# A first dense visit in two pieces of six matmuls, with other steps of a pair between them

## The chip, the cores and the metric

One Trainium2 chip; the program runs on 8 cores, four on each of two dies, each with its own tokens and no exchange between them. The metric is the device time of the slowest core in microseconds, as a median of runs. The engines of a core are TensorE (PE; its weight loads are shown apart as PEld), VectorE (DVE), ScalarE (ACT), GpSimd (POOL) and SyncE (SP, which issues DMAs). Each works through its own queue in order; they meet in semaphores.

## The reference

One layer of a streaming encoder, in float32, for a prompt of 2048 tokens and a sample of 32, model width 1024:

```python
h = rmsnorm(x, norm1_g)
proj = h @ w_in                       # q, k, v | r, k, v, decay, iclr, gate of RWKV-7 | merge gates
att = swa_prompt(q, k, v, attn_sinks)             # sliding window of 128, chunks of 64
rw, S_new, shift_new = rwkv7_mix(p_rw, shift0, S0, ...)
x = x + (sum over branches of sigmoid(gate) * (branch @ w_branch)) @ w_out
h2 = rmsnorm(x, norm2_g)
x = x + (silu(h2 @ w_ffn_gate) * (h2 @ w_ffn_up)) @ w_ffn_down
```

Inside rwkv7_mix each token is mixed with the one before it (token shift: p + (prev - p) * mu), and the state of a head (64 x 64) is changed token by token:

```python
sa = einsum('bhij,bhj->bhi', S, -kk_t)
S = S * w_t + sa (x) (kk_t * a_t) + v_t (x) k_t
o_t = einsum('bhij,bhj->bhi', S, r_t)
```

## The kernel before

Each core owns 256 tokens of the prompt. To have the state at their start it also computes, for the 1792 tokens before them (the prefix), the part of the layer that the state needs: the norm, nine projected planes of 128 features, and the recurrence. The prefix is cut into 7 blocks of 256 tokens (plus a halo of 4 for the token shift) for the dense work, and into pairs of chunks (128 tokens) for the recurrence: pairs 0 to 13 are prefix, 14 and 15 are the core's own, 16 is the sample.

**Dense work.** A plane of a block is a product of 128 x 1024 weights with 1024 x 260 inputs, both split into a rounded high part and a rest (hh and hl, pw_hi and pw_lo): 8 slices of the contraction times 3 products, 24 matmuls into one bank of PSUM. It is a `Tile`, and is done in two halves of four slices (12 matmuls), each of which I call a visit; `FILL` gives the visits their places. A block has 9 planes and so 18 visits, nine in each of two pairs: in the first pair of a block both halves of planes 0 to 3 and the first of plane 4, in the second pair the second half of plane 4 and the planes 5 to 8. Block b >= 2 is done in the pairs 2b-3 and 2b-2, block 1 within pair 0, block 0 ahead of it. When a plane is complete, ScalarE copies it out of its bank with a scale (line 1196), and VectorE adds the shifted product (the correction, line 1580); only then is the bank free. Two banks alternate over the tiles in order of their tags; a norm's single product ms (line 786) is a tile too. In the second pair of a block, ms of a later block stands between planes 4 and 5.

**The recurrence.** Per pair, `elementwise` makes decays, keys and their turned forms from the planes, `inverse` inverts the 64 x 64 triangle of each chunk in levels of packed 32 x 32 products, and `chain` carries the state on. They run staggered: in the window of pair p lie the inverse of p, the elementwise part of p+1 and the chain of p-1. At the front of a window TensorE has

- u (`packed_blocks`, line 901): blocks of the products of a_ and b_ (low rank, 64 deep), into banks 3 and 4,
- lk (`to_tokens`, line 864), into the other halves of banks 3 and 4; VectorE's first cuts, x1, uo and lk (lines 1797, 1790), wait for lk,
- kb0 (`turned`, line 872): keys turned into bank 5, which ScalarE copies out (line 1295),
- za of pair p+1 (line 923): the lora products; its second half goes into bank 5, so it waits for that copy,
- tv and kb1 (line 872): turned values and keys; tv waits for VectorE's lk,
- as0 of pair p-1 (line 1057), then l1 (line 880), the first level of the inverse; it waits for VectorE's copy of the values. Behind l1 VectorE turns the result (y2) and ScalarE copies it (x2), and l2 waits for both.

On VectorE the addition to rhs (line 1864), the decay scans (lines 1735 and 1743, of za's result by way of ScalarE) and y2 (line 1807) follow.

**The order** on each engine is written by `run`: every part of the work is a generator that yields a tag (a planned time) ahead of each step, and `run` takes the step with the lowest tag. A pair's window is 44 units (`TP`), or 11 hops of 4 (`HOP`); the tags within a window are given in hops (`it`, `et` and `ct` for inverse, elementwise and chain). So tags set the order of each queue, and semaphores the waits. A visit has a tag on TensorE (in `product`), and its plane's evacuation has tags on ScalarE and VectorE that are worked out from the tile's `end` (in `dense_out`): `x.end` for the copy, `x.end + 0.4` for the correction. Before, plane 4 ends at 0.775 hops of the second pair; the scans have 1.6, y2 has 2.05.

The lines that the steps ahead touch are these:

Of the kernel before, what the change touches and what calls it, by code (L numbers as in the profile page):

```python
# [19 lines left out]
XB = HALO + BT  # L20
NSC = NS // CORES
XF = CH + OWN + NSC + NS
# [12 lines left out]
PRE_PLANES = 9  # L35
# [1 line left out]
NA = NRW + 6  # L37
DOWN = (8, 8, 6)

FILL = ((0.4, 2.4, 3.6, 4.6, 5.8, 6.6, 7.6, 8.6, 9.5), (0.4, 2.4, 3.6, 4.6, 5.8, 6.6, 7.6, 8.6, 9.5))  # L40

FIRST_FILL = tuple(1.4 + 0.53 * i for i in range(2 * PRE_PLANES))
EVEN = tuple(0.35 + 11 / 14 * i for i in range(14))
# [33 lines left out]
TP = 44.0  # L77
HOP = TP / 11
# [10 lines left out]
def base(p):  # L89
    return 3 * TP + 20.0 + p * TP  # L90
# [6 lines left out]
def side(c, h):  # L97

    return c ^ h // 4


def slot(c, h):

    return 4 * (h % 2) + 2 * c + h // 2 % 2
# [101 lines left out]
class Tile:  # L206


    def __init__(self, key, tag, n, parts, mid=None):
        self.key, self.tag, self.n, self.parts = key, tag, n, parts  # L210
        self.mid = tag + 1.4 if mid is None else mid
        self.end = tag + 0.5 if key[0] in ("sc", "vt", "tr", "pv") else self.mid + 2.8 * (len(parts) - 1) + 1.5 if key[0] not in ("Ba", "Br") else tag + 1.45


class Plan:


    def __init__(self):
        tiles = []

        def add(key, tag, n, parts):
            tiles.append(Tile(key, tag, n, parts))

        def halves(key, tags, n, parts):
            first = next(tags)
            tiles.append(Tile(key, first, n, parts, next(tags)))

        for b in range(NBLK):  # L230
            t0 = base(2 * b) - 3 * TP
            add(("ms", b), 0.5 if b == 0 else t0 - TP + (4.32 if b == 2 else 1.0) * HOP, XB, [None])
            tags = iter([t0 + TP * k + HOP * s for k in range(2) for s in FILL[k]] if b != 1 else [base(0) + HOP * s for s in FIRST_FILL])
            for i in range(PRE_PLANES):
                halves(("P", b, i), tags, XB, [None])
        t0 = base(PRE_PAIRS) - 3 * TP
        self.t_own = t0
        add(("ms", "F"), t0 - TP + 1.0 * HOP, XF, [None])
        tags = iter([t0 + TP * k + HOP * s for k, row in enumerate(OWN_FILL) for s in row])
        for i in range(NRW):  # L240
            halves(("A", i), tags, XA, [(U_A + i, range(KD))])
        for i in range(NRW, NA):
            halves(("A", i), tags, MT if i < NRW + 4 else XF, [(U_A + i, range(KD))])
        for n, (a, kv) in enumerate(ATT):
            t, i = t0 + TP * (3 + n // 2), n % 2
            for kind in ("sc", "vt", "tr", "pv"):
                if kind != "vt":
                    tiles.append(Tile((kind, a, kv), t + HOP * UNIT_FILL[kind][i], 512, [None]))
                elif kv == 0:
                    tiles.append(Tile((kind, a), t + HOP * UNIT_FILL[kind][i], 512, [None]))  # L250
        tags = iter([t0 + TP * (3 + n) + HOP * s for n, row in enumerate((*GATE_FILL, LAST_FILL)) for s in row])
        for i in range(2 * KD):
            halves(("G", i), tags, MT, [(U_G + i, range(KD))])
        self.t_b = t = base(NPAIRS) + 10.1 * HOP

        for d in range(KD):
            add(("Ba", d), base(NPAIRS) + HOP * BRANCH_FILL[d], MT, [(U_B + d // 2, range(4 * (d % 2), 4 * (d % 2) + 4))])
            add(("Br", d), t, MT, [(U_B + KD // 2 + d // 2, range(4 * (d % 2), 4 * (d % 2) + 4))])
            t += 1.5
        t = t + 3.0  # L260
        for d in range(KD):
            add(("W", d), t, MT, [(U_W + d, range(KD))])
            t += 3.0
        t = t + 1.0
        add(("ms", "2"), t + 2.97, MT, [None])
        for j in range(NFF):
            add(("Fg", j), t, MT, [(U_F + 2 * j, range(KD))])
            add(("Fu", j), t + 3.0, MT, [(U_F + 2 * j + 1, range(KD))])
            t += 6.0
        t = t + 3.0  # L270
        u = NU
        for d in range(KD):
            parts = []
            for n in DOWN:
                parts.append((u, range(n)))
                u += 1
            add(("D", d), t, MT, parts)
            t += 8.4
        self.units = u
        t = t + 3.0  # L280
        add(("ms", "3"), t, MT, [None])
        tiles.sort(key=lambda x: x.tag)
        self.tiles, self.by, self.freed = tiles, {x.key: x for x in tiles}, {}
        self.done, self.unit_end = {}, {}
        quanta, count, last = 0, {"A": 0, "V": 0}, {}
        first_late = min(i for i, x in enumerate(tiles) if x.tag >= self.t_b)
        for i, x in enumerate(tiles):

            late = x.tag >= self.t_b
            x.bank = LATE[(i - first_late) % len(LATE)] if late else i % 2  # L290
            x.before, last[x.bank] = last.get(x.bank), x
            for m, part in enumerate(x.parts):
                quanta += 1
                if part:
                    self.unit_end[part[0]] = quanta
            self.done[x.key] = quanta
            e = "A" if x.key[0] in ("G", "sc", "vt", "tr", "pv") or x.key in (("ms", "2"), ("ms", "3")) else "V"
            count[e] += 1
            self.freed[x.key] = e, count[e]
        self.before_full = self.done["P", NBLK - 1, PRE_PLANES - 1]  # L300
        self.lead_read = self.done["P", NBLK - 1, 5]
# [5 lines left out]
def hybrid_layer(nc, xpre, xfull, w, w_down, col, mats, masks, lora_in, kv_cache, st_in, shift_in,  # L307
                 y, st_p, st_s, shift, kv_own, kv_s):
    plan = Plan()
    with ExitStack() as ctx:  # L310
# [221 lines left out]
        def it(p, part):  # L532
            return base(p) + part * HOP
# [187 lines left out]
        def _(pe):  # L721
# [40 lines left out]
            def product():  # L762
                for x in plan.tiles:
                    kind, b, n = x.key[0], x.bank, x.n
# [3 lines left out]
                    if kind == "ms":  # L768
# [11 lines left out]
                        else:  # L780
                            i = NORMS.index(which)
# [9 lines left out]
                    for m, part in enumerate(x.parts):  # L791
# [35 lines left out]
                        for i, k in enumerate(ks):  # L827
                            if x.key == ("W", 0):
                                if k < KD - 2:
                                    pe.wait_ge(m_lo, k + 1)  # L830
                                else:
                                    pe.wait_ge(m_lo_dve, k + 3 - KD)
                            if x.key == ("Fg", 0):
                                pe.wait_ge(r_lo, k + 1)
                            if i == 4 and len(ks) > 4:
                                yield x.mid + 2.8 * m
                                if kind == "P" and x.key[2] == 0:
                                    pe.wait_ge(n_lo, 2 * x.key[1] + 2)
                            if part:
                                hi, lo = (t[unit_buf[u]][:, 128 * k:128 * k + 128] for t in (wh, wl))  # L840
                            else:
                                hi, lo = (t[:, x.key[2], 128 * k:128 * k + 128] for t in (pw_hi, pw_lo))
                            kk_ = k + first
                            starts = m == 0 and i == 0
                            stops = m == len(x.parts) - 1 and i == len(ks) - 1
                            for a, (wt, mov) in enumerate(((hi, mv[0]), (hi, mv[1]), (lo, mv[0]))):
                                mm = pe.matmul(PS[:, b, 0:n], wt, mov[:, kk_, c0:c0 + n],  # L847
                                               start=starts and a == 0, stop=stops and a == 2)
                            if kind == "P" and x.key[2] == PRE_PLANES - 1 and i == 3:
                                mm.then_inc(p_mid, 1)  # L850
# [42 lines left out]
            def packed_blocks(banks, lhs, rhs_, quarters):  # L893


                for j in range(4):
                    for par in (0, 1):
                        for q, k, m in quarters:
                            c = side(q // 2, 2 * j)
                            at = 32 * (slot(c, 2 * j + par) % 4)  # L900
                            mm = pe.matmul(PS[quarter(q), banks[par], at:at + 32],  # L901
                                           tokens_of(lhs, c, half(par), j, 32 * k, 32), tokens_of(rhs_, c, half(par), j, 32 * m, 32),
                                           start=True, stop=True)
                return mm
# [39 lines left out]
            def inverse():  # L944
                b3, b4, b5 = B_I
                for p in PAIRS:
# [6 lines left out]
                        pe.wait_ge(iA, I_A.at(p - 1, "e"))  # L953
                    step("u")
                    packed_blocks((b3, b4), b_, a_, [(q, q % 2, q % 2) for q in range(4)]).then_inc(iT, 1)
                    step("lk")
                    to_tokens(256, lambda c, h: past(h), 4, k_, a_).then_inc(iT, 1)
                    step("kb0")
# [1133 lines left out]
```

## Time and profile before

| | |
|---|---|
| median of 3 runs | 961.5 us (959.39 to 961.67) |
| the profiled execution | 959.66 us, its span 957.9 us, slowest of 8 cores (949.2 to 957.9) |
| TensorE (PE) | 894.3 us busy, 93% |
| weight loads (PEld) | 816.9 us, 85% |
| VectorE (DVE) | 630.3 us, 66% |
| ScalarE (ACT) | 518.3 us, 54% |
| GpSimd (POOL) | 256.7 us, 27% |

The span is that of the slowest core, core 5, from its first instruction to its last. Matmuls are pipelined: their starts are measured, their ends are modelled, so the distance from one start to the next says more than the busy time does. In a timeline a line gives the start and the length in us, the engine, the line of the program, the operation, what it writes and reads, the shape, how many instructions were merged, and in brackets how long the engine had been idle before it and what released it. In a table by stage a line gives the stretch, its length, the busy time of PE, PEld, DVE, ACT and POOL with their instructions, the granted clock of TensorE as a share of 2.4 GHz, the share of the DMA engines and GB/s. The window of a pair begins where u starts, at 107.6 (pair 1), 137.7, 168.7, 202.8, 233.8, 264.4, 296.1, 327.0, 358.0, 389.6 (pair 10) and 421.5 us (pair 11): pairs 1, 3, 5, 7 and 9 are first pairs of a block, 2, 4, 6, 8 and 10 second ones.

### The profile page before, as it was taken

To read this page: it belongs to the slowest core of one execution; us is meant where nothing else is said; L and a number is where in the kernel's file an instruction comes from. 1 tells how busy PE (TensorE), PEld (TensorE's weight loads), DVE (VectorE), ACT (ScalarE), POOL (GpSimd) and SP (SyncE) were. 2 spreads that over 40 slices of the span, in tenths; PEclk is the share of its full clock that TensorE was granted. 3 is DMA by queue.
4 is the path that set the end of the run, shared out by engine and by line. 5 is a ranking of instruction groups with operands and counts; after the bars stand their busy time and mean duration, and the time that the engine had idled before them with its cause. 6 is when DMAs were issued, how large, how long until landed. Compare 5 with 4: busy or idle time off the path is not lost.

```text
span 957.9 us, 38142 instructions; the slowest of 8 cores (949.2 to 957.9 us)
## 1 busy us (share of the span) xinstructions
PE 894.3 (93%) x17379; PEld 816.9 (85%) x17379; DVE 630.3 (66%) x1139; ACT 518.3 (54%) x934; POOL 256.7 (27%) x247
## 2 busy tenths in 40 slices
PE   7888999999999999999999988888799999999996
PEld 6777898788888988888998877767699999999996
DVE  6665667567666676687667666575458767777443
ACT  4644555645656555756666464555455655554441
POOL 0120213231223132223213140300002155555432
PEclk9999999999999999999999998899999999999999
DMA  9210100100101001102332321110148556555661
GB/s 263 76 45 4 47 4 3 48 4 4 49 4 48 3 4 65 45 30 91 95 102 79 110 61 47 53 68 28 47 134 273 173 179 195 178 179 183 181 179 51
DMA packets 30160, 82.13 MB, mean 86 GB/s; under 512 B 3504, under 2 KB 12592, under 8 KB 29872
## 3 DMA queue, kind: packets, MB, share of 16 engines
q1 hardware_dynamic: 29856, 79.43, 26.7%
q8 instruction: 137, 2.24, 0.9%
q10 hardware_dynamic: 144, 0.27, 0.1%
q14 instruction: 23, 0.19, 0.1%
HBM read 77.98 MB, written 1.80 MB: 83 GB/s over the span
## 4 chain that ended last, share of the span: by engine, by line
PE 73%; DVE 12%; ACT 7%; DMA 4%; issue 3%; SPq 0%; DVEq 0%; ACTq 0%
PE PS L847 49%; PE PS L880 5%; PE PS L890 3%; PE PS L872 2%; PE PS L1068 2%; ACT L1129 2%; DMA xr<-xpre 2%; PE PS L901 1%; DVE wl L1549 1%; PE PS L1057 1%; PE PS L1076 1%; ACT nn L1240 1%; PE PS L923 1%; DMA pw_raw<-w 1%; ACT wh L1152 1%
## 5 line engine op out<-in xcount | busy, mean ns | idle before, releaser
L1152 ACT ACTIVATE wh<-raw 128x1024 fp32r<-128x1024 f32 (+1 forms) x120 | 125.1, 1043 | 93.4 <-PE PS L847 90.3
L847 PE MATMUL PS<-hh,pw_hi 128*128 128x260 f32 x504 | 158.4, 314 | 9.1 <-DVE rw L1580 7.0
L847 PE MATMUL PS<-hh,pw_lo 128*128 128x260 f32 x504 | 143.6, 285 | 0.3 <-issue 0.2
L847 PE MATMUL PS<-hl,pw_hi 128*128 128x260 f32 x504 | 143.7, 285 | 0.0
L1549 DVE TENSOR_TENSOR wl<-raw,wh 128x1024 fp32r<-128x1024 f32 (+1 forms) x86 | 107.6, 1252 | 37.3 <-ACT wh L1152 37.0
L847 PEld LDWEIGHTS PS<-hh,pw_hi 128*128 128x128 f32 x504 | 96.2, 191 | 18.5 <-DVE rw L1580 8.3
L847 PE MATMUL PS<-hhf,wh 128*128 128x260 f32 (+2 forms) x288 | 95.9, 333 | 5.9 <-DVE wl L1549 4.1
L847 PE MATMUL PS<-h2h,wh 128*128 128x260 f32 x352 | 99.5, 283 | 1.4 <-DVE h2l L1714 1.4
L847 PE MATMUL PS<-h2h,wl 128*128 128x260 f32 x352 | 99.5, 283 | 0.0
L847 PE MATMUL PS<-h2l,wh 128*128 128x260 f32 x352 | 99.4, 282 | 0.0
L847 PEld LDWEIGHTS PS<-hl,pw_hi 128*128 128x128 f32 x504 | 96.2, 191 | 3.3 <-issue 3.3
L847 PEld LDWEIGHTS PS<-hh,pw_lo 128*128 128x128 f32 x504 | 96.3, 191 | 0.3 <-issue 0.3
L1512 POOL TENSOR_TENSOR wl<-raw,wh 128x1024 fp32r<-128x1024 f32 (+1 forms) x34 | 79.3, 2331 | 59.7 <-ACT wh L1152 59.7
L1504 POOL TENSOR_SCALAR tt<-pair,parity 128x256 f32<-128x256 f32 x34 | 33.3, 989 | 220.4 <-DVE pair L1802 220.4
L847 PE MATMUL PS<-hlf,wh 128*128 128x260 f32 (+2 forms) x288 | 86.0, 299 | 0.0
L847 PE MATMUL PS<-hhf,wl 128*128 128x260 f32 (+2 forms) x288 | 85.8, 298 | 0.0
L1129 ACT ACT_TABLE_LOAD x43 | 55.2, 1283 | 36.0 <-DVE nn L1747 30.1
L847 PEld LDWEIGHTS PS<-h2h,wh 128*128 128x128 f32 x352 | 66.1, 188 | 1.7 <-DVE h2l L1714 1.6
L1580 DVE SCALAR_TENSOR_TENSOR rw<-PS,cst,rw 128x256 f32<-128x256 f32 x63 | 30.4, 482 | 55.8 <-ACT rw L1196 55.6
L847 PEld LDWEIGHTS PS<-hhf,wh 128*128 128x128 f32 x288 | 56.4, 196 | 11.8 <-ACT gates L1226 4.5
L847 PEld LDWEIGHTS PS<-h2h,wl 128*128 128x128 f32 x352 | 66.3, 188 | 0.0
L847 PEld LDWEIGHTS PS<-h2l,wh 128*128 128x128 f32 x352 | 66.1, 188 | 0.0
(258 smaller groups left out, 2220.5 us busy)
## 6 DMA issues: line engine op xcount, KB each, us to landing
raw<-w SPq DMA_DIRECT2D x96, 512.0 KB, 4.0
raw<-w_down SPq DMA_DIRECT2D x16, 512.0 KB, 4.1
xr<-xpre SPq DMA_DIRECT2D x7, 1040.0 KB, 7.3
pw_raw<-w SPq DMA_DIRECT2D x9, 512.0 KB, 13.4
raw<-w_down SPq DMA_DIRECT2D x8, 384.0 KB, 3.5
xff<-xfull SPq DMA_DIRECT2D x1, 1424.0 KB, 6.9
xres<-xfull SPq DMA_DIRECT2D x1, 1040.0 KB, 7.2
y<-xres SPq DMA_DIRECT2D x2, 390.0 KB, 2.7
```

The lines of the kernel that those rows point to most:

```text
L847: mm = pe.matmul(PS[:, b, 0:n], wt, mov[:, kk_, c0:c0 + n], start=starts and a == 0, stop=stops and a == 2)
L872: mm = pe.transpose(PS[:, b, 128 * j:128 * j + 128], planes_(j), mat[:, M_ID])
L880: mm = pe.matmul(PS[quarter(q), b, 32 * h:32 * h + 32], lhs[quarter(q), h, :], rhs_[quarter(q), h, :], start=True, stop=True)
L890: mm = pe.matmul(out[quarter(q), :, h, :], lhs[quarter(q), h, :], pair[quarter(q), :, h, :], start=True, stop=True)
L901: mm = pe.matmul(PS[quarter(q), banks[par], at:at + 32], tokens_of(lhs, c, half(par), j, 32 * k, 32), tokens_of(rhs_, c, half(par), j, 32 ...
L1068: mm = pe.matmul(PS[half(1 - c), (B_RHS, B_UP)[h // 4], CH * n:CH * n + CH], tt[i][half(r), s, :], rhs[half(r), s, :], start=True, stop=True)
L1129: act.preload_act_table_set(name)
L1152: act.activation(wh[i][:, 0:n], raw[raw_buf[u]][:, 0:n], ACT.Copy).then_inc(hi_done, 1)
L1504: pool.tensor_scalar(tt[p % 2][:, :, 32 * k:32 * k + 32], s1[:, 0], parity[:, k:k + 1], None, ALU.mult).then_inc(iG, 1)
L1512: pool.tensor_tensor(wl[i][:, 0:n], raw[raw_buf[u]][:, 0:n], wh[i][:, 0:n], ALU.subtract).then_inc(lo_done["G"], 1)
L1549: dve.tensor_tensor(wl[i][:, 0:n], raw[raw_buf[u]][:, 0:n], wh[i][:, 0:n], ALU.subtract).then_inc(lo_done["V"], 1)
L1580: return dve.scalar_tensor_tensor(out=out, in0=prev, scalar=cst[:, C_MU + i:C_MU + i + 1], in1=out, op0=ALU.mult, op1=ALU.add)
```

## The change

The first visit of each of the pairs 1 to 10 gets the tag 0.05 instead of 0.4, and is cut: behind two of its four slices (six matmuls) a second tag, 1.6, is yielded. In a first pair that is plane 0's first half (`split[2]`), in a second pair plane 4's second half (`split[6]`), whose `end` moves with it: to 1.8 hops. The inverse yields a tag of 0.1 between u and lk. So the first six matmuls come between u and lk, and lk, kb0, za, tv, kb1 and as0 follow, then the second six, then l1. ms has the tag 1.75 instead of 1.0 (that of block 2 stays at 4.32). Block 0 has the same tags, without an inverse beside it; block 1 is left as it was. No instruction is added but for the pieces' order.

```diff
-FILL = ((0.4, 2.4, 3.6, 4.6, 5.8, 6.6, 7.6, 8.6, 9.5), (0.4, 2.4, 3.6, 4.6, 5.8, 6.6, 7.6, 8.6, 9.5))
+SPLIT = 0.05, 1.6
+FILL = ((SPLIT[0], 2.4, 3.6, 4.6, 5.8, 6.6, 7.6, 8.6, 9.5), (SPLIT[0], 2.4, 3.6, 4.6, 5.8, 6.6, 7.6, 8.6, 9.5))
...
         self.mid = tag + 1.4 if mid is None else mid
+        self.split = {}
...
             tiles.append(Tile(key, first, n, parts, next(tags)))
+            if key[0] == "P" and key[1] != 1:
+                x = tiles[-1]
+                later = (SPLIT[1] - SPLIT[0]) * HOP
+                if key[2] == 0:
+                    x.split[2] = x.tag + later
+                elif key[2] == PRE_PLANES // 2:
+                    x.split[6] = x.mid + later
+                    x.end = x.mid + later + 0.8
...
-            add(("ms", b), 0.5 if b == 0 else t0 - TP + (4.32 if b == 2 else 1.0) * HOP, XB, [None])
+            add(("ms", b), 0.5 if b == 0 else t0 - TP + (4.32 if b == 2 else 1.75) * HOP, XB, [None])
...
-        add(("ms", "F"), t0 - TP + 1.0 * HOP, XF, [None])
+        add(("ms", "F"), t0 - TP + 1.75 * HOP, XF, [None])
...
+                            if i in x.split:
+                                yield x.split[i]
...
                     packed_blocks((b3, b4), b_, a_, [(q, q % 2, q % 2) for q in range(4)]).then_inc(iT, 1)
+                    yield it(p, 0.1)
                     step("lk")
```

## Rows read from the trace of the kernel before

**Rows 1.** The page's chain of waits, shares of the span by engine

```profile
PE 73%; DVE 12%; ACT 7%; DMA 4%; issue 3%; SPq 0%; DVEq 0%; ACTq 0%
```

**Rows 2.** Table by stage: two pairs, and the front of pair 11

```profile
168.70:202.80 34.10, 31.82 (x846) 28.04 (x842) 20.64 (x43) 20.04 (x38) 7.80 (x10) 0.95 0.12 35
202.80:233.80 31.00, 30.53 (x853) 27.07 (x845) 21.75 (x47) 16.61 (x37) 7.98 (x10) 1.00 0.01 3
...
421.50:426.00 4.50, 2.66 (x105) 2.37 (x106) 4.47 (x6) 4.47 (x6) 0.73 (x1) 1.00 0.37 120
```

**Rows 3.** TensorE's timeline, front of a second pair (pair 6)

```profile
264.41 0.76 PE L901 MATMUL PS<-at,bk 64*32 64x32 f32 x64
265.09 0.69 PE L864 MATMUL PS<-at,bk 64*64 64x64 f32 x32
265.72 0.66 PE L872 MATMUL PS<-mat,bk 128*128 128x128 f32 x4
266.13 0.37 PE L847 MATMUL PS<-hh,pw_hi 128*128 128x260 f32 x1
266.34 0.28 PE L847 MATMUL PS<-hl,pw_hi 128*128 128x260 f32 x1
...
267.54 0.28 PE L847 MATMUL PS<-hh,pw_lo 128*128 128x260 f32 x1
267.75 1.16 PE L923 MATMUL PS<-rw,lora 64*128 64x128 f32 x16
268.84 0.71 PE L786 MATMUL PS<-sq,mat 128*128 128x260 f32 x2
269.38 0.60 PE L872 MATMUL PS<-mat,rw 128*128 128x128 f32 x4
...
270.35 0.46 PE L1057 MATMUL PS<-st,at 64*64 64x64 f32 x16
270.88 0.74 PE L880 MATMUL PS<-pack,pack 32*32 32x32 f32 x64
271.56 0.39 PE L847 MATMUL PS<-hh,pw_hi 128*128 128x260 f32 x1
```

**Rows 4.** TensorE's timeline in a first pair (pair 5): front, and a later visit

```profile
237.44 1.16 PE L923 MATMUL PS<-rw,lora 64*128 64x128 f32 x16 [0.25 <-ACT kb L1295]
238.94 0.66 PE L872 MATMUL PS<-mat,rw 128*128 128x128 f32 x4 [0.33 <-DVE lk L1790]
...
250.94 0.46 PE L1057 MATMUL PS<-st,at 64*64 64x64 f32 x16
251.34 0.39 PE L847 MATMUL PS<-hh,pw_hi 128*128 128x260 f32 x1
```

**Rows 5.** ScalarE's timeline: kb0's copies in pairs 5 and 6, plane 4's copy

```profile
236.72 0.58 ACT L1295 ACTIVATE kb<-PS 128x512 f32<-128x512 f32 x1
...
266.47 0.60 ACT L1295 ACTIVATE kb<-PS 128x512 f32<-128x512 f32 x1 [1.33 <-PE PS L872]
267.86 0.47 ACT L1196 ACTIVATE rw<-PS,omu 128x256 f32<-128x256 f32 x1 [0.79 <-PE PS L847]
```

**Rows 6.** VectorE's timeline: lk in pair 5, the front of pair 6

```profile
238.20 0.68 DVE L1790 TENSOR_TENSOR lk<-PS,mask 128x512 f32<-128x512 f32 x1
...
266.53 0.68 DVE L1790 TENSOR_TENSOR lk<-PS,mask 128x512 f32<-128x512 f32 x1
...
268.37 0.48 DVE L1580 SCALAR_TENSOR_TENSOR rw<-PS,cst,rw 128x256 f32<-128x256 f32 x1 [0.81 <-ACT rw L1196]
...
270.88 0.42 DVE L1864 TENSOR_TENSOR rhs<-rhs,PS 128x256 f32<-128x256 f32 x1
271.22 0.42 DVE L1735 TENSOR_SCALAR zz__79<-zz__79 128x512 f32<-128x512 f32 x1
271.67 1.37 DVE L1743 TENSOR_TENSOR_SCAN cc__80<-scanm,zz__79 128x128 f32<-128x128 f32 x4
```

**Rows 7.** TensorE's timeline, block 0: the start of plane 5

```profile
41.97 0.39 PE L847 MATMUL PS<-hh,pw_hi 128*128 128x260 f32 x1 [0.71 <-DVE rw L1580]
```

## The prediction

> **What bounds the kernel now.** I read the chain of waits first: the reader is to see that most of it is TensorE [rows 1]. Then the table by stage: in the prefix pairs TensorE is busy nearly all the time, 30.53 of 31.0 us in the pair that begins at 202.8 [rows 2]. So in these pairs what TensorE executes, in the order in which it stands in its queue, is the time; a step that is moved costs nothing by itself, but every wait that the new order makes is paid in full, since nothing behind it in the queue can start. The third view is TensorE's timeline at the front of a pair, with its starts: in a second pair of a block there is no gap from 264.41 to 271.56 [rows 3]; in a first pair there are two small ones, 0.25 us ahead of the lora products (released by ScalarE's copy of kb0) and 0.33 us ahead of the turned values (released by VectorE's lk) [rows 4]. The last views are ScalarE's and VectorE's timelines of the same stretches, to see how near those releases lie [rows 5, 6].
>
> **The change part by part.** The first visit (twelve matmuls) of pairs 1 to 10 stood between kb0 and the lora products za. Now six of it stand between u and lk, and six between as0 and the inverse's l1. There are five first pairs (visit: the first half of plane 0) and five second pairs (second half of plane 4, whose result is then complete); the norm's product ms is moved in each second pair from ahead of the turned values to behind the second six. The same is done in block 0, ahead of pair 0's inverse, where only plane 4's visit has other steps between its pieces. In pair 0 and from pair 11 on nothing has a tag between 0.0 and 0.1 hops, so the order there is the old one. No DMA is moved.
>
> *What a piece costs.* Twelve matmuls take 266.13 to 267.75 = 1.62 us: 0.21 from the first start to the second, 0.12 each after that (266.34 to 267.54 for ten), 0.21 from the last to what follows [rows 3]. Six: 0.21 + 4 x 0.12 + 0.21 = 0.90. The halving as such adds 0.18 a pair where TensorE does not wait.
>
> The Trainium skill ("TensorE: Matmul & The Clock Gate", Part 2: What happens when you issue a matmul) says that weight loads are pulled ahead of running matmuls. By that rule a second start would be hidden, six would cost 6 x 0.12 = 0.72, and the sum below would be 10 x 0.18 = 1.8 us less; the 0.21 at each end in this trace speaks against it, and I go by the rows.
>
> *The cover that is gone.* za writes into the bank that kb0 filled, so it waits for ScalarE's copy of kb0. Until now 1.62 us of visit lay between the two; now nothing does. From kb0's start to the copy's it is 265.72 to 266.47 = 0.75, the copy takes 0.60 [rows 3, 5], and from its end to za 237.30 to 237.44 = 0.14 [rows 4, 5]: za comes 1.49 us after kb0's start, where kb0 alone holds TensorE for 0.41. Behind za in the queue stand the turned values, kb1, as0 and l1; all are late with it. VectorE's lk is not next: it starts when lk is through, so 0.90 later than now, and would end at 267.21 + 0.90 = 268.11 in the second pair [rows 6], ahead of the values that wait for it.
>
> *A second pair, from u.* u 0.68, six 0.90, lk 0.63, kb0 to za 1.49, za 1.09, values and kb1 0.97: as0 starts 5.76 us after u, instead of 5.94 (270.35 - 264.41) [rows 3]. Then as0 0.40 (250.94 to 251.34, as ahead of any visit) [rows 4], six 0.90, ms 0.54: l1 at 7.60 instead of 6.47, and the next visit, plane 5, could start 0.68 later at 8.28, instead of 7.15 (271.56) [rows 3]. It cannot. Banks alternate and ms stands between planes 4 and 5, so plane 5 takes plane 4's bank and waits for VectorE's correction of plane 4. Until now that ran at 268.37 to 268.85 [rows 6], 2.7 us ahead of need. Now plane 4 ends with the second six, and its correction has a tag (1.9 hops) behind the decay scans (1.6). VectorE's path from as0: 0.53 to the rhs addition, 0.34 and 0.45 to the scans, 1.37 for them, 0.48 for the correction [rows 3, 6], and 0.06 to TensorE (238.88 to 238.94) [rows 4, 6]: 5.76 + 3.23 = 8.99. ScalarE's part of the evacuation (0.47 us, starting some 0.3 after the last matmul [rows 3, 5]) is done before the scans are. So plane 5 waits 0.7 us more and starts at 8.99 instead of 7.15: **1.84 us late**. The copy of ms stands behind the correction and ahead of the next turn on VectorE; with 0.4 us each that is done over a microsecond before plane 5's matmuls are, so it costs nothing; were the visit not there, it would be 0.4.
>
> *A first pair.* It begins at 233.8 [rows 2]. kb0 would now start at 233.8 + 0.68 + 0.90 + 0.63 = 236.01 and its copy 0.75 later at 236.76; it started at 236.72 anyway, behind other ScalarE work [rows 5]. So za stays at about 237.44, and the values stay at 238.94, as lk on VectorE (which ends at 238.88) does not move [rows 4, 6]. The twelve matmuls filled this stretch; now only six do, and six come behind it. l1 is late by 0.40 + 0.90 - 0.53 (as0 to l1 now [rows 3]) = **0.77 us**.
>
> *Bounds.* No row shows a lora product straight behind kb0. The one end is a wait hidden throughout (za straight behind kb0's 0.41: 1.08 less in each second pair); the other is 1.49 and, in a first pair too, the full 0.90. I take the values above since ScalarE's rows give the copy itself. For plane 5's wait the ends are 0 and 0.7; I take 0.7, because the order on VectorE is fixed by the tags.
>
> *Block 0.* There plane 5 already waits 0.71 us for that correction, at 41.97 [rows 7], and the scans come ahead of it too, so the wait grows; but this stretch waits for VectorE and loads rather than for TensorE. Between 0 and the 1.8 of a second pair I take 1.0.
>
> **The sum.** 5 x 0.77 + 5 x 1.84 + 1.0 = 3.9 + 9.2 + 1.0 = 14.1 us. What follows l1 is driven by l1, so I see nothing that takes this back. The profiled execution took 959.66 us (span 957.9), which gives 973.8; it lies 1.8 below the median of 961.5, by which it is 975.6. Forecast: 975 us.
>
> **Rivals.**
> 1. *Plane 5 does not wait* (the correction gets through before l1 is done, for instance because the scans start earlier). The 0.7 us go in five pairs: 975 - 3.5 = 971.5, and 970.5 if block 0 costs nothing. For it: ScalarE's half is ready early. Against: VectorE's order.
> 2. *The stalls pull the clock down.* In the pair from 168.7 to 202.8 the granted clock is 0.95 on average: 34.1 x 0.05 x 2 = 3.4 us at the lower level (1.2 GHz instead of 2.4), which costs 1.7 us [rows 2]. New stalls of about 1.0 and 0.7 us in every second pair might bring such a fall in some of them; three more are 980, all five 983.5. Against it: in the stretch from 421.5 to 426.0 TensorE is busy for 2.66 of 4.50 us and the clock stays at 1.00 [rows 2]. The Trainium skill ("TensorE: Matmul & The Clock Gate", Part 1: The HAM clock gate) says that the lower clock is the default and that activity releases it; by that each added idle stretch is a risk, whose price is that of the row.
> 3. *Faster.* TensorE's last gaps close: the 0.25 + 0.33 us of a first pair [rows 4] and the 0.47 of a second [rows 2], 5.3 us over ten pairs, because the second six give l1's inputs time and the first six give u's. Less 10 x 0.18 for the halving that is 3.5 us: 958. It decides only if za does not wait for kb0's copy, that is, if the copy ended within the 0.41 us after kb0's start; it begins 0.75 after it.
> 4. *Nothing to see*: later waits of a pair take up the delay. The trace has 0.47 us a second pair to take it up with [rows 2]: at most 2.4 of the 14.1, so this needs a sum that is wrong as a whole.
>
> **How the numbers follow.** Forecast 0.65 (972.5 to 978.5), rival 1 0.14, rival 2 0.14, rival 3 0.04, rival 4 0.03. About 0.3% (2.9 us) is what can be told from no change here. The range leaves out rivals 3 and 4 and the far end of 2: from 968 (rival 1, with a part of the first pairs' loss hidden as well) to 981 (three falls of the clock). Faster 0.04, same 0.03, slower 0.93.
>
> **What would show it.** In the changed kernel's waits TensorE should wait for ScalarE's copy of kb0 ahead of the lora products in each of the ten pairs, about 1 us at a time (now 0.25, in first pairs alone); for VectorE's correction ahead of plane 5 about 0.7 us in the five second pairs; and from one u to the next first pairs should take some 0.8 and second pairs some 1.8 us longer. The forecast is wrong if za follows kb0 without a wait, if the correction stands ahead of the scans, or if a pair's later part gets shorter by as much as the front gets longer.

## The result and the profile after

The changed kernel takes 973.3 us (median of 4 runs, 971.65 to 975.21); the kernel before took 961.47 (959.39 to 961.67) beside it. The ratio is 1.0129, 95% interval [1.011, 1.0148]: the medians lie 11.8 us apart, and the interval is 10.6 to 14.2 us. The forecast was 975.0, with 968 to 981 as its range. The profiled execution took 972.8 us with a span of 971.0 (core 3, the slowest; the cores lie between 964.4 and 971.0). It is 13.1 longer than that of before; the forecast's sum for it was 14.1.

The chain of waits by engine, from the page, answers [rows 1]: TensorE's share rose by one point.

```profile
PE 74%; DVE 11%; ACT 7%; issue 3%; DMA 3%; SPq 0%; DVEq 0%; ACTq 0%
```

The list of TensorE's waits between 118 and 445 us (line, what it waited for, total us, times, longest) has three lines that matter here:

```profile
PE PS L935 <- ACT kb L1308: 7.5, 9, 0.8
PE PS L859 <- DVE rw L1593: 3.0, 5, 0.6
...
PE PS L884 <- DVE lk L1803: 1.0, 4, 0.3
```

za (now line 935) waits for ScalarE's copy of kb0 in all nine split pairs that begin in this stretch, about 0.83 us each; the first product of plane 5 (line 859) waits for VectorE's correction (line 1593) in the five second pairs, 0.6 each; the turned values still wait for lk in four first pairs. In [rows 3] a second pair had neither of the first two.

The table by stage, pairs 4 and 5 of core 3 (columns as in [rows 2], busy PE, PEld, DVE, ACT, POOL, then granted clock, DMA share, GB/s):

```profile
207.11:239.84 32.73, 30.86 (x852) 27.04 (x845) 21.57 (x47) 16.63 (x37) 7.95 (x10) 1.00 0.01 3
239.84:272.04 32.20, 30.46 (x848) 26.80 (x842) 20.57 (x43) 20.21 (x38) 7.83 (x10) 1.00 0.12 37
```

Pair 4 is the pair of the second of [rows 2]. Its length went from 31.00 to 32.73; TensorE's busy time rose by 0.33 only, its idle time from 0.47 to 1.87. So four fifths of the loss is waiting, and at a granted clock of 1.00. That answers rival 2 for the prefix pairs, and the risk that the Trainium skill ("TensorE: Matmul & The Clock Gate", Part 1: The HAM clock gate) made of new idle stretches: none of these stalls of 0.6 to 0.84 us brought a fall; the granted clock was 1.00 in the pairs 1 to 10 on all eight cores. The row of 0.95 from which rival 2 took its price [rows 2] goes with a longer stop: there TensorE stood for 1.58 us in l2 (its lines are shown below, with the odd pairs), and the clock was at the lower level from 181.71 to 185.12 us.

The front of this second pair on TensorE, to be laid beside [rows 3] (starts, so that the distance to the next line is what a step holds the queue):

```profile
207.11 0.76 PE L913 MATMUL PS<-at,bk 64*32 64x32 f32 x64
207.80 0.39 PE L859 MATMUL PS<-hh,pw_hi 128*128 128x260 f32 x1
...
208.72 0.69 PE L876 MATMUL PS<-at,bk 64*64 64x64 f32 x32
209.35 0.65 PE L884 MATMUL PS<-mat,bk 128*128 128x128 f32 x4
210.84 1.16 PE L935 MATMUL PS<-rw,lora 64*128 64x128 f32 x16 [0.84 <-ACT kb L1308]
211.94 0.65 PE L884 MATMUL PS<-mat,rw 128*128 128x128 f32 x4
212.43 0.60 PE L884 MATMUL PS<-mat,bk 128*128 128x128 f32 x4
212.96 0.46 PE L1070 MATMUL PS<-st,at 64*64 64x64 f32 x16
213.35 0.39 PE L859 MATMUL PS<-hh,pw_hi 128*128 128x260 f32 x1
...
214.17 0.60 PE L796 MATMUL PS<-sq,mat 128*128 128x260 f32 x2
214.70 0.75 PE L892 MATMUL PS<-pack,pack 32*32 32x32 f32 x64
216.08 0.39 PE L859 MATMUL PS<-hh,pw_hi 128*128 128x260 f32 x1 [0.62 <-DVE rw L1593]
```

ScalarE's and VectorE's lines of the same stretch answer [rows 5, 6]: kb0's copy, then plane 4's copy, the scans and the correction behind them.

```profile
210.10 0.60 ACT L1308 ACTIVATE kb<-PS 128x512 f32<-128x512 f32 x1 [2.25 <-PE PS L884]
...
214.37 0.47 ACT L1209 ACTIVATE rw<-PS,omu 128x256 f32<-128x256 f32 x1 [0.19 <-PE PS L859]
```

```profile
214.28 1.37 DVE L1756 TENSOR_TENSOR_SCAN cc__80<-scanm,zz__79 128x128 f32<-128x128 f32 x4
215.57 0.46 DVE L1593 SCALAR_TENSOR_TENSOR rw<-PS,cst,rw 128x256 f32<-128x256 f32 x1
```

In a first pair (pair 5, from u at 239.84), beside [rows 4]:

```profile
242.06 0.66 PE L884 MATMUL PS<-mat,bk 128*128 128x128 f32 x4
243.55 1.16 PE L935 MATMUL PS<-rw,lora 64*128 64x128 f32 x16 [0.84 <-ACT kb L1308]
244.97 0.66 PE L884 MATMUL PS<-mat,rw 128*128 128x128 f32 x4 [0.26 <-DVE lk L1803]
...
245.99 0.46 PE L1070 MATMUL PS<-st,at 64*64 64x64 f32 x16
246.39 0.39 PE L859 MATMUL PS<-hh,pw_hi 128*128 128x260 f32 x1
...
247.30 0.75 PE L892 MATMUL PS<-pack,pack 32*32 32x32 f32 x64
```

And plane 5 of block 0, beside [rows 7]; its wait was 0.71:

```profile
46.37 0.59 PE L859 MATMUL PS<-hh,pw_hi 128*128 128x260 f32 x1 [2.13 <-DVE rw L1593]
```

From one u to the next (medians of the eight cores), the difference to before, pair by pair:

| pair | 1 | 2 | 3 | 4 | 5 | 6 | 7 | 8 | 9 | 10 |
|---|---|---|---|---|---|---|---|---|---|---|
| us more | 0.82 | 1.77 | 0.23 | 1.77 | 1.60 | 2.05 | 0.71 | 1.76 | 0.79 | 0.94 |

That is 12.4 of the 14.0 us by which the cores' median span grew. 1.5 lie ahead of pair 1. From pair 11 on, where the order is the old one, no pair differs by more than 0.13.

### The profile page after: what moved, and what is told of

Its sections match the earlier page's. It is cut to its first block, busy times and chain, and to the rows that moved or that the text cites. A ratio compares the mean times of both kernels' runs of the same rounds, so it can differ in the third digit from the quotient of the medians.

```text
span 971.0 us, 38142 instructions; the slowest of 8 cores (964.4 to 971.0 us)
## 1 busy us (share of the span) xinstructions
PE 897.9 (92%) x17379; PEld 817.5 (84%) x17379; DVE 628.6 (65%) x1139; ACT 518.8 (53%) x934; POOL 257.2 (26%) x247
## 4 chain that ended last, share of the span: by engine, by line
PE 74%; DVE 11%; ACT 7%; issue 3%; DMA 3%; SPq 0%; DVEq 0%; ACTq 0%
PE PS L859 50%; PE PS L892 4%; PE PS L902 3%; PE PS L884 2%; DMA xr<-xpre 2%; PE PS L1081 2%; ACT L1142 2%; PE PS L935 1%; PE PS L913 1%; PE PS L1070 1%; PE PS L1089 1%; PE PS L941 1%; DMA pw_raw<-w 1%; DVE wl L1562 1%; ACT nn L1253 1%
## 5 line engine op out<-in xcount | busy, mean ns | idle before, releaser
L859 PEld LDWEIGHTS PS<-hh,pw_hi 128*128 128x128 f32 x504 | 96.2, 191 | 23.8 <-DVE rw L1593 13.1
L859 PEld LDWEIGHTS PS<-hhf,wh 128*128 128x128 f32 x288 | 56.7, 197 | 11.9 <-ACT gates L1239 4.5
## 6 DMA issues: line engine op xcount, KB each, us to landing
pw_raw<-w SPq DMA_DIRECT2D x9, 512.0 KB, 13.1
```

Of the source, the lines that this page charges most:

```text
L859: mm = pe.matmul(PS[:, b, 0:n], wt, mov[:, kk_, c0:c0 + n], start=starts and a == 0, stop=stops and a == 2)
```

## The experiments

The theory, step by step: (a) without the visit between them, za waits for the chain kb0, copy, za of 1.49 us; (b) plane 4 finished late puts its correction behind the scans, and plane 5 waits 0.7 for it; (c) a first pair loses only what now stands behind as0. The main rival: cutting a visit costs by itself, wherever the pieces stand. A second question came with the result: why pairs 3, 5 and 10 are off their size. In the diffs, "-" is the changed kernel unless the text says otherwise.

**One kind of pair at a time.** First the change in first pairs alone (second pairs keep their visit whole at 0.4 and ms at 1.0), then in second pairs alone:

```diff
-FILL = ((SPLIT[0], 2.4, ...), (SPLIT[0], 2.4, ...))
+FILL = ((SPLIT[0], 2.4, ...), (0.4, 2.4, ...))
-                elif key[2] == PRE_PLANES // 2:
+                elif False:
```

> The visit is cut in first pairs alone (plane 0); second pairs, block 0 and ms are as before. Theory (TensorE loses the cover between kb0 and the lora products; in a first pair the wait is set by ScalarE and VectorE anyway, so only the second six matmuls, 0.8 us, come on top): 5 x 0.79 = +4 us on the kernel before, about 965.4, and from one u to the next 0.8 longer in pairs 1, 3, 5, 7, 9 alone. Rival (it is the cutting itself, a second start of a visit and more switches between kinds of matmul, so that each of the ten pairs pays alike): half of the change's 12 us, about 967.5.

```diff
-FILL = ((SPLIT[0], 2.4, ...), (SPLIT[0], 2.4, ...))
+FILL = ((0.4, 2.4, ...), (SPLIT[0], 2.4, ...))
-                if key[2] == 0:
-                    x.split[2] = x.tag + later
-                elif key[2] == PRE_PLANES // 2:
+                if key[2] == PRE_PLANES // 2:
```

> The visit is cut in second pairs alone (plane 4, with block 0's, and ms moved); first pairs as before. Theory: 4 x 1.77 + 0.94 (pair 10) + 1.5 (block 0) = +9.5 us on the kernel before, about 971; second pairs keep a wait of 0.9 for kb0's copy and of 0.7 for plane 4's correction. Rival (each of ten pairs pays alike): about 967.5.

Measured: first pairs alone 964.7 us, ratio 1.0053 [1.0034, 1.0071]; second pairs alone, with block 0's, 969.6, 1.0104 [1.0079, 1.0129]. The two losses add up to a little more than that of the change (1.0157 for 1.0129; the intervals meet). By pairs they are clean but for 3, 5 and 10: in the first kernel pairs 2, 4, 6 and 8 are within 0.04 of before and pairs 1, 7 and 9 are 0.82, 0.72 and 1.00 longer (3 and 5: 0.50 and 1.54; 10: 0.54 shorter); in the second, pairs 2, 4, 6, 8 are 1.76 to 1.92 longer and pairs 1, 5, 7 within 0.10. So about two thirds of the loss is the second pairs' and block 0's, and each kind loses in its own pairs.

**The first six back to where the visit was**, between kb0 and za; all else, the cut too, stays:

```diff
-SPLIT = 0.05, 1.6
+SPLIT = 0.4, 1.6
```

> As the changed kernel, but the first six matmuls stand where the whole visit stood, between kb0 and the lora products; cut, second six and ms as changed. Theory (the lost cover): in a second pair kb0 0.41 and six 0.90 cover all but 0.18 of the 1.49 us, so it gets 0.9 shorter, a first pair stays as it is in the changed kernel since ScalarE and VectorE set it: 5 x 0.9 = 4.5 us less than the change, about 969. Plane 5's wait stays at 0.7. Rival (the cutting itself): the number of pieces is the same, so about 973.

Measured: 969.7 us, ratio 1.0105 [1.0078, 1.0131]. In a second pair za no longer waits for the copy (kb0 and za of pair 6, TensorE's timeline), while plane 5 waits as in the change:

```profile
274.14 0.66 PE L884 MATMUL PS<-mat,bk 128*128 128x128 f32 x4
...
275.63 1.16 PE L935 MATMUL PS<-rw,lora 64*128 64x128 f32 x16
...
280.88 0.39 PE L859 MATMUL PS<-hh,pw_hi 128*128 128x260 f32 x1 [0.63 <-DVE rw L1593]
```

kb0 to za is 1.49 again, but filled with the six, so the stall's 0.9 us are gone: pairs 2 and 8 take 31.81 and 31.80 us, 0.91 less than in the change. First pairs keep their +0.73 to 0.75 (pairs 1, 7, 9), as (c) has it: there kb0's copy comes late on ScalarE's own account. This is (a), and against the rival: the same cut costs 0.9 less a pair at another place. By the two ratios the time gained 2.3 us (1.0129 less 1.0105, of 961), fewer than the 4.5 of five pairs, and their intervals meet, so the totals alone would not show it. Pair 4 lost 2.26 against before instead of 0.85, with a wait of 1.27 us within lk (core 1; five cores have one) that no engine released.

**No correction of plane 4.** VectorE's correction is left out for plane 4 of every block but 1 (that part of the token shift is missing from the planes), and ScalarE's copy frees the bank (the lines that hand the release to ScalarE are left out here):

```diff
...
+                        if 6 in x.split:
+                            continue
                         yield x.end + 0.4
```

> As the changed kernel, but VectorE's correction (token shift) of plane 4 is left out in all blocks but block 1, and ScalarE's copy frees the bank. Theory (plane 5 waits for a correction that stands behind the scans): that wait of 0.7 us goes in five second pairs, 4 x 0.7 + 0.5 (pair 10), and up to 1.5 in block 0: 3.3 to 5 us less than the change, about 968.5 to 970. Rival (the wait only moves on, to l2, which waits for y2 and x2 behind the same scans): l2 starts when it starts in the changed kernel, about 973.

Measured: ratio 1.0117 with a wide interval, [1.0059, 1.0175], which tells nothing here. The trace does: l1 and plane 5 of pair 4 follow each other without a gap, 0.69 us apart instead of 1.38.

```profile
213.22 0.75 PE L894 MATMUL PS<-pack,pack 32*32 32x32 f32 x64
213.91 0.39 PE L861 MATMUL PS<-hh,pw_hi 128*128 128x260 f32 x1
```

Pairs 2 and 8 take 32.02 us, 0.70 less than in the change, and no later wait of theirs grew. This is (b), with its size. That it is the scans and not the late end as such is read from the trace of the change alone: ScalarE's copy of plane 4 ended at 214.84, and the correction began at 215.57, behind the scans.

**All twelve between u and lk**, not cut; ms stays at 1.75:

```diff
-            if key[0] == "P" and key[1] != 1:
+            if False:
```

> As the changed kernel, but the visit is not cut: all twelve matmuls stand between u and lk. Theory: a second pair still pays for kb0's copy (0.41 + 1.08 us) but not for a second start, and plane 4 ends early, so plane 5 does not wait: 0.95 us more than before; a first pair has the lora products 0.8 later and the turned values 0.4 later, so 0.35 more. Sum 5 x 0.35 + 5 x 0.95 = +6.5 us, ratio about 1.007. Rival (it is the cutting): as before, 1.000.

Measured: 973.1 us, ratio 1.0139 [1.0118, 1.016]. The expectation missed. Plane 5 follows l1 without a wait, but pairs 2, 4 and 8 are 2.04 us longer than before, more than in the change. The timelines of ScalarE, VectorE and TensorE in pair 6 (u at 270.68) show a new wait ahead of the values:

```profile
274.39 0.60 ACT L1308 ACTIVATE kb<-PS 128x512 f32<-128x512 f32 x1 [2.98 <-PE PS L884]
274.88 0.47 ACT L1209 ACTIVATE rw<-PS,omu 128x256 f32<-128x256 f32 x1
...
275.39 0.48 DVE L1593 SCALAR_TENSOR_TENSOR rw<-PS,cst,rw 128x256 f32<-128x256 f32 x1 [4.98 <-ACT rw L1209]
275.79 0.74 DVE L1810 TENSOR_TENSOR pack<-PS,cmask 128x256 f32<-128x256 f32 x2
...
277.18 0.66 PE L884 MATMUL PS<-mat,rw 128*128 128x128 f32 x4 [0.89 <-DVE lk L1803]
```

Plane 4 now ends early, so its correction has an earlier tag than VectorE's first cuts; but ScalarE's part of the evacuation stands behind kb0's copy. VectorE sits idle for 4.98 us ahead of the correction with the cuts queued behind it, lk is late, and the turned values wait 0.89 for it. In pair 2 of this kernel rival 2 shows too: on cores 0 and 3 the granted clock fell 0.3 us after the second of its two waits, 0.84 ahead of za and 0.89 ahead of the values, and the pair took 34.5 us beside 33.0 on the other six, which had the same waits. First pairs missed as well, by less: 7 and 9 lost 0.61 instead of 0.35, as l1 now waits 0.34 for ScalarE's copy of the values.

To test that reading, plane 4's end is set 0.35 hops later in the same kernel, so that the correction falls behind the cuts:

```diff
+            if key[0] == "P" and key[1] != 1 and key[2] == PRE_PLANES // 2:
+                tiles[-1].end += 0.35 * HOP
```

> As e6 (the whole visit between u and lk), with plane 4's evacuation at the tags it has in the kernel before (0.775 and 0.875 hops instead of 0.425 and 0.525). Theory (in e6 VectorE's correction of plane 4 stood ahead of the inverse's first cut and held it up by over a microsecond): the 0.96 us that the turned values waited in a second pair go, so second pairs take 32.0 instead of 33.0, about 0.95 more than before; first pairs stay as in e6. Rival (lk comes too late whatever VectorE does before it): 33.0.

Measured: 967.1 us (one run); pairs 2, 4 and 8 take 32.04 us, as expected. The values follow za without a wait (271.14 behind 270.05):

```profile
270.05 1.16 PE L937 MATMUL PS<-rw,lora 64*128 64x128 f32 x16 [0.84 <-ACT kb L1310]
271.14 0.66 PE L886 MATMUL PS<-mat,rw 128*128 128x128 f32 x4
```

So the miss is settled: the order of two tags in VectorE's queue was worth 1.0 us a second pair.

**Block 0 as before**, the ten pairs as in the change (ms of block 1 and the first visits of block 0 get their old tags too):

```diff
-            if key[0] == "P" and key[1] != 1:
+            if key[0] == "P" and key[1] > 1:
```

> The changed kernel with block 0 (its tags, and the ms beside it) as before. Theory: u of pair 0 and of pair 1 start as in the kernel before (59.1 and 106.5 us, medians of the cores) instead of 61.3 and 107.9, and the pairs 1 to 10 are as in the changed kernel. Rival (those two differences are run to run): no difference.

Measured: 971.6 us (one run). u of pair 0 starts at 59.04, as before (59.09; 61.32 in the change), u of pair 1 at 106.93 (106.49; 107.94). The ten pairs lost 12.5 us in sum, as in the change, though not pair by pair (4: 2.65, 5: 1.42, 6: 1.52). Plane 5's wait in block 0 is 0.42 to 0.71 where it is seen here, and 2.11 to 2.14 on every core in the kernels that finish block 0's plane 4 late and keep its correction. So the change adds 1.42 there on the three cores that showed a wait of 0.71 before; on the other five none of over 0.3 was seen before. What arrives at pair 1 is less sure: over all kernels its u lies between 103.9 and 108.1 with plane 4's visit of block 0 whole, and between 107.1 and 108.7 with it cut.

**The odd pairs: a load and TensorE's "issue" waits.** First pairs 5 and 7 had, before, gaps of 0.25 and 0.33 us [rows 4], as the norm's rounding stood on ScalarE and VectorE ahead of kb0's copy and lk. I moved that rounding later, in the kernel before and in the change:

```diff
-  ... "hi1": t + TP + 10.45 * HOP, "lo1": t + TP + 10.9 * HOP
+  ... "hi1": t + TP + 11.4 * HOP, "lo1": t + TP + 11.9 * HOP
```

(and block 2's from 10.8 and 11.0 to 11.4 and 11.9).

> The kernel before, uncut, with one other edit: the second half of a block's rounding (ScalarE's hh, 1.06 us, VectorE's hl, 1.24 us) gets the tags 11.4 and 11.9 hops instead of 10.45 and 10.9, so behind kb0's copy and behind the inverse's first cuts. Theory (in a first pair these two hold up kb0's copy and lk, and nothing else does): the lora products start 0.3 us earlier, the turned values 0.7, as in a second pair; 4 x 0.7 + 0.24 (pair 1) = 3 us less than the kernel before, ratio 0.997. Rival (something else holds the front, or the rounding now collides with z or the values): no gain, or the second visit waits for hl.

> The changed kernel with the rounding's second half moved as in e7. Theory: in a first pair kb0's copy is now set by kb0 itself, 1.49 us after its start, so the lora products stay where they are in the changed kernel, and only the 0.33 us ahead of the turned values go: from one u to the next 31.0 instead of 31.35 in pairs 3, 5, 7 and 9; second pairs as in the changed kernel. Rival (the stall ahead of the lora products is ScalarE's queue): the lora products come 0.7 earlier too.

Measured: before with the edit, 962.3 us, ratio 1.0014 [0.9998, 1.0031]; the change with it, 972.1 (one run). The gaps closed as expected: pairs 5 and 7 take 30.13 (0.48 less) and, in the change, 31.01 (0.34 less in pair 7; pairs 3 and 9, of which 31.0 was expected too, take 32.46 and 32.19). But no time came of it. Pairs 4, 9 and 11 became 1.33, 0.79 and 1.50 longer, and pair 3 2.8, 1.8 of it in its l2; on five cores the granted clock was 0.95 in that pair, which took 34.0 to 34.5 us there and 32.6 to 32.7 on the three at 1.00. There TensorE stops ahead of the same instruction as before, the 52nd of 64, for longer. In the kernel before, TensorE's timeline and SyncE's line of the input load:

```profile
178.35 0.96 PE L890 MATMUL PS<-pair,pack 32*32 32x64 f32 x51
180.89 0.41 PE L890 MATMUL PS<-pair,pack 32*32 32x64 f32 x13 [1.58 <-issue]
...
172.53 0.54 SPq L661 DMA_DIRECT2D xr<-xpre  x1
```

The same lines with the rounding later:

```profile
177.18 0.96 PE L890 MATMUL PS<-pair,pack 32*32 32x64 f32 x51
180.28 0.42 PE L890 MATMUL PS<-pair,pack 32*32 32x64 f32 x13 [2.13 <-issue]
...
172.91 0.54 SPq L661 DMA_DIRECT2D xr<-xpre  x1
```

No engine released it. What runs beside it is the load of the next block's input, 1040 KB, issued some 4 us after u; from 176 to 178 in the trace of before the DMA engines are full and move 349 GB/s. My reading is that TensorE's instructions are late: the page lists instruction transfers on DMA queues of their own, and the load holds the engines that move them. The test is to load in four parts, the later three each behind another level of the inverse (the first three loads stay whole), in the kernel before and in that with the rounding late:

```diff
-                    sp.dma_start(xr[:], xpre[...]).then_inc(x_ld, 16)
...
+                    for m in range(4):
+                        if m:
+                            yield it(p, 1.0 + m)
+                            sp.wait_ge(iT, I_T.at(p, f"l{m}"))
+                        sp.dma_start(xr[:, 2 * m:2 * m + 2], xpre[:, 2 * m:2 * m + 2, ...]).then_inc(x_ld, 16)
...
```

> The kernel before, with the load in four parts alone. Theory: the waits without a releaser at l2 of pair 3 (0.5 to 1.9 us) go, pair 3 takes 30.6 like pairs 5 and 7, the rest stays: ratio 0.999. Rival: pair 3 stays at 31.2 or more.

> As e7 (uncut, the rounding's second half later), and the load of the next block's input (1040 KB, in first pairs) is issued in four parts, behind hl, l1, l2 and l3, instead of at once. Theory (TensorE's instructions are fetched by the same DMA engines; the load fills them for some 4 us, and TensorE then runs out of instructions at l2 of pair 3, the later the load the longer): the wait at l2 of pair 3 (2.1 us or more in e7) goes, first pairs take 30.15 each, and the kernel is 2 to 3 us faster than before, ratio 0.997 to 0.998. Rival (the wait has nothing to do with the load): it stays, ratio 1.000 to 1.002 as in e7.

Measured: in parts alone 958.3 us, ratio 0.9985 [0.997, 1.0]; in parts with the rounding late 958.5, 0.9984 [0.9972, 0.9996]. The second beats the kernel before, by 1.5 us, and so the changed one; the interval of the first reaches 1.0. In pair 3 the wait in l2 is gone or small, l2 in one piece (core 1 of the first of them):

```profile
180.01 1.30 PE L898 MATMUL PS<-pair,pack 32*32 32x64 f32 x64
...
202.25 0.62 PE L872 MATMUL PS<-at,bk 64*64 64x64 f32 x25
203.86 0.34 PE L872 MATMUL PS<-at,bk 64*64 64x64 f32 x7 [1.00 <-issue]
```

From its start to the next step l2 takes 1.03 to 1.25 us on the eight cores instead of 1.50 to 2.89 before; in the second version it takes 1.03 to 1.78 instead of 3.11 to 3.88 with the edit above. But pair 3 as a whole missed: it takes 31.26 us in the first and 31.00 in the second, where 30.6 and 30.15 were expected (31.36 before). On half the cores or more, other waits of the same kind of 0.2 to 0.6 us stand in it. Pair 4 became 1.46 longer in the first: its wait in lk, ahead of the 26th of 32 products, stands on five cores; before it was there on three. So it is shown that the load's form decides the wait in l2, and that such waits turn up at other places in its stead.

**What TensorE waits for there.** Section 3 of the page of the kernel before (DMA queue, kind: packets, MB, share) has a queue that moves instructions:

```profile
q8 instruction: 137, 2.24, 0.9%
```

Each of these packets holds 16 KB. TensorE's part of the trace has 35174 instructions (matmuls, weight loads, and 416 of its queue): 137 stretches of 256 and a rest. Counted in order, all 376 waits without a releaser of over 0.15 us in the pairs 1 to 11 of the thirteen traces, on all cores, stand at the same place in a stretch of 256, within three instructions. Paired in order, stretch by stretch, the packet had ended 1.19 to 1.79 us (median 1.45) before each of these waits did; at the 7216 such places without a wait a median of 2.95, and nowhere less than 0.9. So what TensorE waits for is its instructions.

What makes them late is seen in their packets' starts. Ahead of pair 3's l2 the packet starts 1.6 to 3.0 us after TensorE has passed the end of the stretch before, and just ahead of the load's last bytes, in the kernel before; 3.2 to 3.9 with the rounding late; 0.9 to 1.1 in the changed kernel, and 1.0 to 1.3 with the load in parts alone. In pair 5 it starts within 0.5 us of the load's first bytes in the kernel before, and nothing waits; in the changed kernel TensorE passes that place 0.4 us later from u (core 3 beside core 5 of before), the load is under way, and the packet starts 2.6 to 3.1 us after it. So where the end of a stretch falls within the load's four microseconds sets the wait, and an edit that shifts the queue by half a microsecond can move it. The two versions above take the same time though pairs 5 and 7 are 0.5 shorter in the second; its pair 9 is 0.9 longer than before (0.65 in the first), with waits of the same kind, and why they fall there stays open.

## Why the prediction was right, and where it was off

- **The cover.** kb0 to za was forecast at 1.49 and measured 1.49 (209.35 to 210.84), on all cores in the second pairs 4, 6 and 10. lk was not next, as said: it was done at 210.84 on VectorE, 1.1 us ahead of the values. The end that hid the wait throughout falls.
- **The pieces.** Six were put at 0.90; between u and lk they take 0.92, in a first pair ahead of l1 0.91, and 0.82 ahead of ms. The last is of the visit's own form, and there the 0.1 us at the change of form is missing. By the rule of the Trainium skill ("TensorE: Matmul & The Clock Gate", Part 2: What happens when you issue a matmul) all would have been 0.72; the measurement decides, and the rows' 0.21 at a change of form was the better guide.
- **A second pair.** l1 was forecast 7.60 us after u and came 7.59 after it; plane 5 at 8.99 and came at 8.97, after a wait of 0.62 by its row (0.70 by the starts). Forecast +1.84; measured +1.77 in pairs 2 and 4 and +1.76 in pair 8. The experiments without the stall (0.91) and without the correction (0.70) show both terms one by one. Rival 1 falls.
- **A first pair.** Forecast +0.77; pairs 1, 7 and 9 have 0.82, 0.71 and 0.79. The front is as late as it was and what stands behind as0 is the loss.
- **Block 0.** I took 1.0 between 0 and 1.8; the wait grew by 1.42 and 1.5 came through to pair 1, of which one pair of executions says little, as the spread above shows. On cores 1, 2 and 3 the granted clock was 0.74 to 0.79 from 42 to 50 us, where all cores had 0.98 or more before; on the others it was 1.00. So something like rival 2 may have happened here; it is not separated.
- **The step that failed** is the sentence that nothing takes the delay back. Pair 3 lost only 0.23: before, its l2 waited 0.5 to 1.9 us; on core 5 it began at 178.35, and the load moved its last bytes at about 178.8. Now, on core 3, these move at about 184.3, l2 begins at 185.79, and it takes 1.03 to 1.15 us on the eight cores. The delay was paid out of that wait. A wait of the same kind came new in pair 5, where l2 takes 1.77 to 2.10 us instead of 1.03: its instructions now fall into the load's stretch, as shown above. Pair 10 lost 0.94 instead of 1.84: before, most cores had such a wait in as1, which cost up to 0.63 (between cores without one the loss is 1.56), and plane 5 waits 0.55 there, not 0.70. I had counted the 0.47 us of idle time in a second pair and not looked at the "issue" waits of the first pairs, though the trace showed them.
- **The sum** was 14.1 for the profiled execution, which took 13.1 more: 5 x 1.84 and 5 x 0.77 were to be 13.1 in the pairs and were 12.4; block 0 had 0.5 more; the rest of the program was 0.5 shorter (medians over the cores, which do not add up exactly). By the median the sum gave 975.6, stated as 975; the measured 973.3 lies 2.3 below that, 1.0 by the sum and 1.3 since the profiled execution this time lay 0.5 below its median, where I had carried over the 1.8 of before. That the total came so close is in part luck: pairs 3 and 10 lost 0.5 and 0.9 less than forecast, pair 5 and block 0 0.8 and 0.5 more.
- **Rivals 3 and 4.** Rival 3 would have needed za without its wait; the gap of 0.33 ahead of the values stayed as 0.26 [rows 4]. Rival 4, that later waits take up the delay, came true in pairs 3 and 10 alone, for about 1.2 us together.

## What to carry to other kernels

A piece of filler work between a product and the next product into the same bank is cover for the copy between them: before it is moved, add up product, copy and the two hand-overs (here 1.49 us) and see what fills that time afterwards. A tile that is finished later, or earlier, changes its release's place in another engine's queue; here that was worth 0.7 us behind a scan, and 1.0 us when it came too early and blocked the work behind it. And a delay is paid in full only until the next wait that doesn't move with it: look for those, the waits without a releaser among them, before writing that nothing takes it back.

## What was not expected of the hardware

TensorE can stop without any engine or semaphore holding it: 0.5 to 2.9 us beside a load of 1040 KB that fills the DMA engines (349 GB/s), and in pairs 3 and 4 always ahead of the same instruction of the queue (the 52nd product of l2, the 26th of lk), on some cores for longer than on others. The 376 such waits of over 0.15 us in thirteen traces stand, within three instructions, 256 or a multiple of it apart in the queue, and end 1.19 to 1.79 us after a packet of 16 KB on the queue that moves instructions: it is these that TensorE waits for. Loading in four parts took the wait to 0.2 us or less in l2 of pair 3 of the kernel before, but not those elsewhere. A shift of 0.8 us in the queue made it go in pair 3 and another come in pair 5: such waits can take up, or give back, more than an edit of 0.5 us a pair brings. The longer ones cost twice: on core 5 of the kernel before the granted clock fell to 0.50, some 0.8 us after the stop of 1.58 us had ended, and that pair took 34.16 us beside 31.20 to 32.06 on the other cores.
